# Where a layer kernel turns its tokens, stages its weights, and computes its output gate

**Profile.** How to read it: one execution, slowest core, us unless ns; L and a number is a source line. 1 busy time by engine, 2 the same in 40 slices (tenths; PEclk the granted TensorE clock), 3 DMA queues, 4 the chain that set the end, 5 groups by cost and what they waited for, 6 DMA issues and landing times. The chain is left out here.

```text
span 1538.2 us, 13860 instructions; the slowest of 8 cores (1520.0 to 1538.2 us)
## 1 busy us (share of the span) xinstructions
PE 912.9 (59%) x4506; PEld 623.7 (41%) x4506; DVE 760.7 (49%) x935; ACT 296.2 (19%) x455; POOL 401.9 (26%) x317
## 2 busy tenths in 40 slices
PE   1597578888898968598774999998820000000005
PEld 0154445555656756467553788862310000000001
DVE  4432235464545653455451120002259988677786
ACT  4212323333323432121112222111100000000001
POOL 0112320212114102111000000000136768687650
PEclk9688689989998979788885989898865555555555
DMA  8997287575857360655452444669999999999994
GB/s 266 341 339 248 92 279 264 183 246 195 276 189 249 122 227 28 206 177 189 139 159 96 158 170 161 208 223 335 344 332 343 334 341 340 339 341 336 341 341 160
DMA packets 78775, 371.42 MB, mean 241 GB/s; under 512 B 9816, under 2 KB 16792, under 8 KB 50096
## 3 DMA queue, kind: packets, MB, share of 16 engines
q1 hardware_dynamic: 56784, 228.41, 44.2%
q0 software_dynamic: 18432, 134.23, 25.6%
q10 hardware_dynamic: 3488, 7.90, 1.3%
HBM read 360.51 MB, written 9.99 MB: 241 GB/s over the span
## 5 line engine op out<-in xcount | busy, mean ns | idle before, releaser
L1527 PE MATMUL p_rows<-x_own,twice_identity 64*64 64x512 f32 x8 | 7.8, 1080 | 354.6 <-DVE h L1659 354.6
L1407 POOL DMA_INDIRECT ring<-in_u,expert x64 | 116.0, 1812 | 353.2 <-PE p_rows L1478 286.7
L119 PE MATMUL p_unit<-h_hi,unit_high 128*128 128x512 f32 x384 | 176.5, 460 | 18.9 <-PEq L468 6.8
L1624 DVE SCALAR_TENSOR_TENSOR mod_scale<-ring,h 128x2048 f32<-128x2048 f32 x64 | 146.7, 2293 | 34.5 <-DMA ring<-in_u,expert 29.4
L120 PE MATMUL p_unit<-h_lo,unit_high 128*128 128x512 f32 x384 | 162.0, 422 | 0.0
L121 PE MATMUL p_unit<-h_hi,unit_low 128*128 128x512 f32 x384 | 160.9, 419 | 0.0
L1407 POOL DMA_INDIRECT ring<-in_v,expert x64 | 145.6, 2275 | 51.3 <-DVE mod_gate L1659 19.8
L176 DVE SCALAR_TENSOR_TENSOR mod_acc<-ada,c_act,mod_acc 128x1024 f32<-128x1024 f32 x75 | 100.7, 1343 | 105.7 <-DMA ada<-in_w_ada 103.4
L1527 PEld LDWEIGHTS p_rows<-x_own,twice_identity 64*64 64x64 f32 x8 | 1.1, 202 | 360.2 <-issue 360.2
L119 PEld LDWEIGHTS p_unit<-h_hi,unit_high 128*128 128x128 f32 x384 | 81.3, 212 | 85.5 <-issue 70.6
L99 DVE TENSOR_TENSOR unit_low<-unit_raw,unit_high 128x2048 fp32r<-128x2048 f32 x24 | 55.7, 2323 | 105.6 <-ACT unit_high L93 105.6
(11 more groups left out here) (290 smaller groups left out, 1701.2 us busy)
## 6 DMA issues: line engine op xcount, KB each, us to landing
ada<-in_w_ada SPq DMA_DIRECT2D x80, 512.0 KB, 5.0
ada_stage<-in_w_ada SPq DMA_DIRECT2D x32, 1024.0 KB, 14.1
unit_raw<-in_w_head SPq DMA_DIRECT2D x24, 1024.0 KB, 8.2
light<-in_w_light SPq DMA_DIRECT2D x48, 512.0 KB, 6.5
value_weights<-in_w_iv SPq DMA_DIRECT2D x32, 512.0 KB, 4.7
ring<-in_w_out SPq DMA_DIRECT2D x16, 1024.0 KB, 7.2
ring<-in_w_query SPq DMA_DIRECT2D x16, 1024.0 KB, 30.8
ada_0b<-in_w_ada SPq DMA_DIRECT2D x24, 512.0 KB, 4.1
```

The costliest lines, as they stand in the source:

```text
L119: mm(dst, hi[:, w], tok(k.h_hi, kt), start=kt == 0, stop=False)
L1407: nc.gpsimd.indirect_dma_start(ring[row_place(n)][:], None, dram[table], bass.IndirectOffsetOnAxis(expert[:, pick:pick + 1], 0)).then_inc( ...
L1624: v.scalar_tensor_tensor(products[:], ring[row_place(pick)][:], 1.0, h2[:], ALU.mult, ALU.mult, accum_out=pre[:, pick:pick + 1]).then_inc( ...
```

**Old kernel.**

- median of 3 runs: 1546.64 us (1542.11 to 1564.18)
- profiled execution: 1539.7 us, span 1538.2 us
- `opening`: 0 to about 191 us
- `gates_and_weights`: about 191 to 620 us; in 191 to 300 us TensorE is busy 90.08 of 109 us at a granted clock of 0.91 of full speed, DMA share 0.72
- `keys_and_weights`, `weighted_sums`: from 620 us; in 790 to 860 us TensorE is busy 42.67 of 70 us at 0.70, DMA share 0.29
- experts: 1060 to 1538 us: DMA share 0.95, 325 GB/s
- TensorE, whole span: busy 912.9 us (59%)

**Computes.**

```python
h  = rmsnorm(x, norm1_g) * (1.0 + sc1) + sh1          # shift, scale from silu(c) @ w_ada + b_ada
hc = rmsnorm(ctx, norm1_g) * (1.0 + csc1) + csh1
q, zf, zb, i, g, dq, dk, dv = split(h @ w_in)          # eight parts of 1024 columns; the same of hc
# recurrent heads (8 of 128): f = lb + (1 - lb) * sigmoid(z), key = 1 - f, both directions
o  = recurrence(silu(q), f_fwd, i) + recurrence(silu(q), f_bwd, i, reversed)
hg = rmsnorm(o) * hg_norm_g * silu(g)
# differential attention (8 heads): softmax(q1 k1) - lam * softmax(q2 k2), rotary positions
da = subln((p1 - lam * p2) @ dv)
x  = x + g1 * (concat(hg, da) @ w_out)
x  = x + g2 * peer(rmsnorm(x) * (1.0 + sc2) + sh2)     # 8 * 16 experts of 16384 for each token
return rmsnorm(x, final_norm_g)
```

**Modification.**

- The 16 turnings of tokens leave `opening` and go into `gates_and_weights`, at steps 1, 3 and 5 of each head's eight, with one buffer for the sum and one for the turned tile, each awaited before the next. The store to `ht` goes with them.
- Unit weights are loaded and split in halves of 512 KB: five raw buffers and three high buffers of half a unit, in place of three and two of a whole unit.
- In `gates_and_weights` four of the six light groups stay, one load in every second step after the first four; the second modulation has four buffers for two; levels of the recurrence are made a head at a time rather than in pairs.
- The output gate's two light groups move to the end of `keys_and_weights` (16 loads through the modulation's buffers, of which there are three for two), and their folding and activation into `weighted_sums`.
- The first modulation has six buffers for five.

```diff
-RAWS = 3
+RAWS = 5
...
+HALVES = [(n, j) for j in range(2) for n in range(OPENING_UNITS)] + [(n, j) for n in range(OPENING_UNITS, HEAD_UNITS) for j in range(2)]
+HALF = UNIT // 2
+HIGHS = 3
...
+def load_half(sp, k, dram, m):
...
+    if m >= RAWS:
+        sp.wait_ge(k.z["used"], m - RAWS + 1)
+    n, j = HALVES[m]
+    sp.dma_start(k.raw[m % RAWS][:], dram["w_head"][n, :, j * HALF:(j + 1) * HALF]).then_inc(k.raw_in[m % RAWS], 16)
...
+def split_high(nc, act, k, m):
...
+    act.wait_ge(k.raw_in[m % RAWS], 16 * (m // RAWS) + 16)
+    if m >= HIGHS:
+        act.wait_ge(k.z["used"], m - HIGHS + 1)
+    nc.scalar.activation(k.hi[m % HIGHS][:], k.raw[m % RAWS][:], ACT.Copy).then_inc(k.z["hi"], 1)
...
@@ opening
-STAGES = 5
+STAGES = 6
...
                 for t in range(4):
                     shifted(4 * q + t)
-                    if q == 3 and t < 2:
-                        keep_turned(10 + t)
...
-            for t in range(12, KT):
-                keep_turned(t)
-            split_high(nc, act, k, 2)
-            act.wait_ge(kz["used"], 1)
+            split_high(nc, act, k, 4)
+            act.wait_ge(kz["used"], done_with(0))
...
             turn_row(MOD1_CHUNKS - 1)
-            for t in range(8, 12):
-                turn_tokens(t)
             step(3, 0)
-            turn_tokens(12)
             step(3, 1)
-            for t in range(13, KT):
-                turn_tokens(t)
...
@@ gates_and_weights
-LIGHT_GROUPS = 6
+QUERY_GROUPS = 4
 LIGHT_STAGES = 2
-LIGHTS_AT = [2] * 4 + [1] * (8 * (LIGHT_GROUPS - 1))
+LIGHTS_AT = [2] * 4 + [1, 0] * (8 * (QUERY_GROUPS - 1))
 LIGHTS_AT += [0] * (GATE_STEPS - len(LIGHTS_AT))
+TURNS_AT = {8 * (t // 3) + 1 + 2 * (t % 3): t for t in range(KT)}
...
-        st, acc, bias, mrow = [sb(f"ada2_{s}", [P, WIDE]) for s in range(2)], sb("mod2_acc", [P, WIDE]), sb("mod2_bias", [1, WIDE]), sb("mod2_row", [1, 512])
+        st, acc, bias, mrow = [sb(f"ada2_{s}", [P, WIDE]) for s in range(4)], sb("mod2_acc", [P, WIDE]), sb("mod2_bias", [1, WIDE]), sb("mod2_row", [1, 512])
...
             for b in range(GATE_STEPS):
                 n, q = OPENING_UNITS + b // 4, b % 4
-                for l in lights_at(b + 1):
-                    load_light(l)
-                if q == 1:
-                    load_unit(sp, k, dram, n + 2)
-                load_wide(b + 1)
...
+                if q % 2 == 0:
+                    load_half(sp, k, dram, half_of(n, q // 2) + 4)
+                for l in lights_at(b):
+                    if l + LIGHT_STAGES < 8 * QUERY_GROUPS:
+                        load_light(l + LIGHT_STAGES)
+                load_wide(b + 2)
...
+            whole_tokens(0)
             for h in range(HEADS):
                 keys(h)
                 decayed(h)
-                if h % 2:
-                    exponents(h // 2)
+                if 3 * h + 1 < KT:
+                    whole_tokens(3 * h + 1)
+                exponents(h)
+                for t in (3 * h + 2, 3 * h + 3):
+                    if t < KT:
+                        whole_tokens(t)
...
+            def keep_turned(t):
+                act.wait_ge(z["turn"], t + 1)
+                if t:
+                    act.wait_ge(z["turned_out"], 16 * t)
+                a(turned[:], S[:, 0:TOK], ACT.Copy).then_inc(z["turned"], 1)
+                act.wait_ge(z["turned"], t + 1)
+                act.dma_start(dram["ht"][t], turned[:]).then_inc(z["turned_out"], 16)
...
+            def turn_tokens(b):
+                t, h = TURNS_AT[b], b // 8
+                pe.wait_ge(z["whole"], t + 1)
+                if t:
+                    pe.wait_ge(z["turned"], t)
+                if h:
+                    pe.wait_ge(z["col"], h)
+                for n in range(TT):
+                    last = nc.tensor.transpose(S[:, n * P:(n + 1) * P], whole[:, n * P:(n + 1) * P], k.ident[:])
+                last.then_inc(z["turn"], 1)
...
@@ keys_and_weights
+GATE_GROUPS = 2
+GATE_LIGHTS = 8 * GATE_GROUPS
+GATE_LIGHTS_AT = {24: range(0, 5), 25: range(5, 11), 26: range(11, GATE_LIGHTS)}
...
+            for l in range(GATE_LIGHTS):
+                i = KT * wide.groups + l
+                if l < len(st):
+                    sp.wait_ge(z["acc"], 17 * wide.groups)
+                else:
+                    sp.wait_ge(z["l_used"], l - len(st) + 1)
+                sp.dma_start(st[i % len(st)][:], dram["w_light"][QUERY_GROUPS + l // 8, :, l % 8 * LIGHT:(l % 8 + 1) * LIGHT]).then_inc(s_a[i % len(st)], 16)
...
+            def gate_light(l):
...
+                for t in range(2):
+                    kt, side = 2 * (l % 8) + t, slice(t * OWN, (t + 1) * OWN)
+                    last = mm(M[side, :], own[:, kt], st[i % len(st)][:, t * 512:(t + 1) * 512], start=kt < 2, stop=kt >= KT - 2)
+                last.then_inc(z["l_used"], 1)
...
-                if b == 0:
+                if b == 1:
                     prepare()
                 if b - 1 in ROTATED_AT:
                     maxima(ROTATED_AT[b - 1])
+                    weights(ROTATED_AT[b - 1])
                 if b in ROTATED_AT:
                     sines(ROTATED_AT[b])
-                products = wide.at(b)
-                for i in products[:1]:
-                    wide.product(nc, dve, k, z, st, s_a, acc, bias, z["bias_in"], i)
-                if b - 1 in ROTATED_AT:
-                    weights(ROTATED_AT[b - 1])
-                for i in products[1:]:
+                for i in wide.at(b):
                     wide.product(nc, dve, k, z, st, s_a, acc, bias, z["bias_in"], i)
...
@@ weighted_sums
+            def fold_gates():
+                pe.wait_ge(z["dup_in"], 32)
+                for h in range(HEADS):
+                    last = mm(U[:, h * OWN:(h + 1) * OWN], k.gate_rows[:, h // 4, h % 4 * P:(h % 4 + 1) * P], dup[:], start=True, stop=True)
+                last.then_inc(z["part"], 1)
```

More of the change, by code:

```diff
@@ L207, in opening @@
         row = [sb(f"mod_row{s}", [P, 512]) for s in range(2)]
-        turned = [sb(f"turned{s}", [P, TOK]) for s in range(2)]
         sums = sb("rstd_row", [P, TOK])
@@ L218, in opening @@
         ss_lat, ss_ctx = S[:, 0:SEQ], S[:, SEQ:TOK]
-        names = "small small_too c_sig c_act c_wide ones sq sqd ss ln rstd mod_used row col mod gain g h_hi h_lo whole turn turned gamma_in lb"
+        names = "small small_too c_sig c_act c_wide ones sq sqd ss ln rstd mod_used row col mod gain g h_hi h_lo gamma_in lb"
         z = {n: sem("p1_" + n) for n in names.split()}
-        s_x, s_in, s_out = ([sem(f"p1_{n}{s}") for s in range(w)] for n, w in (("x_in", 4), ("ada_in", STAGES), ("turned_out", 2)))
+        s_x, s_in = ([sem(f"p1_{n}{s}") for s in range(w)] for n, w in (("x_in", 4), ("ada_in", STAGES)))
         block = ctx.enter_context(nc.Block())
@@ L241, in _ @@
                 if i in (3, 4):
[L242 to L246, removed]
+                    load_half(sp, k, dram, 2 * (i - 3))
+                    load_half(sp, k, dram, 2 * (i - 3) + 1)
+                if i == 24:
+                    load_half(sp, k, dram, 4)
+            for m in range(5, 7):
+                load_half(sp, k, dram, m)
         @block.gpsimd
@@ L300, in _ @@
             a(sums[:], sums[:], ACT.Exp, scale=-0.5).then_inc(z["rstd"], 1)
-            for n in range(OPENING_UNITS):
-                split_high(nc, act, k, n)
+            for m in range(3):
+                split_high(nc, act, k, m)
             copy_row(0)
@@ L372, in _ @@
                 add_squares(t)
-            for n in range(OPENING_UNITS):
-                split_low(nc, dve, k, n)
+            for m in range(3):
+                split_low(nc, dve, k, m)
             for q in range(4):
@@ L381, in _ @@
                     low(4 * q + t)
-            split_low(nc, dve, k, 2)
+                if q == 2:
+                    split_low(nc, dve, k, 3)
+            split_low(nc, dve, k, 4)
         @block.tensor
         def _(pe):
-            mm, tr = nc.tensor.matmul, nc.tensor.transpose
+            mm = nc.tensor.matmul
             pe.wait_ge(z["c_wide"], 1)
@@ L416, in step @@
                 quarter_of_unit(nc, pe, k, u, q)
[L418 to L427, removed]
             sum_squares()
@@ L479, in gates_and_weights @@
         kd = (sb("decayed_min", [P, MINT]), sb("decayed_maj", [P, TOK + 1]))
-        lf_own, cum_o, key_o = sb("log_own", [P, 2, OWN]), sb("cum_own", [P, 2, 2, OWN + 1]), sb("key_own", [P, 2, 2, OWN])
+        lf_own, cum_o, key_o = sb("log_own", [P, 2, OWN]), sb("cum_own", [P, 2, 1, OWN + 1]), sb("key_own", [P, 2, 1, OWN])
         tail, qi = sb("decay_tail", [P, 3]), sb("query_decayed", [P, 2, OWN])
-        lev, diag = sb("levels", [P, LEVELS, 2, 2 * OWN]), sb("diag_key", [P, 2, OWN])
+        lev, diag = sb("levels", [P, LEVELS, 2, OWN]), sb("diag_key", [P, 1, OWN])
         masks, prod = sb("level_masks", [OWN, LEVELS + 1, OWN]), sb("masked", [OWN, (LEVELS + 1) * OWN])
[L484 to L487, removed]
+        share = sb("recurrence_weights", [P, SHARE])
```

(72 more changed lines are left out.)

240 lines of the change are left out of this document (117 added, 123 removed).

**Outcome.** The kernel now needs 5.2% less time.

The changed kernel took 1464.43 us (median; 1460.35 to 1466.15) beside 1545.74 us for the kernel before in the same measurements: ratio 0.9478, 95% interval 0.9447 to 0.9508, so 81 us less. The profiled execution has a span of 1464.2 us. Where one of a kernel's executions was some per cent longer, with one die's cores at a lower clock, the medians here include it and the ratios leave it out.

What follows compares the result with a forecast made beforehand. Up to about 860 us TensorE's ordered program was taken to carry the path, the experts waiting behind. Opening -14, gates' stage -30, keys' stage +14 and -12, folding +2 give -40 us: 1506 us, range 1475 to 1536 us.

Steps and rivals of the forecast that it cites:

- 35 us off for light loads spaced out: Gates' stage: TensorE waits 45.4 us for light loads; two buffers and a load every second step take 35 us off.
- 20 us for a third of their matmuls: Gates' stage: a third of the light matmuls leaves, 58.8 / 3 = 20 us off.
- 25 us back for turnings and waits: Gates' stage: 16 turnings add 15 us, new waits about 10 us; net for the stage 30 us off.
- The turnings cost 15 us and about 10 us of waits: Gates' stage: 16 turnings at 0.84 us or more; waits for the turned copy, GpSimd's sums and levels per head.
- The opening: 14 us off: Opening: without turnings, trailing transposes and store go, and copies no longer delay the low parts; 14 us off.
- 14 us on for the gate's loads: Keys' stage: 16 light loads at the end through three buffers, about 22 us, 8 hidden behind the last head's chain.
- 12 us off for the rotated key: Keys' stage: 26.5 us of waits for the rotated key shrink as VectorE waits less for modulation loads; 12 us off.
- The folding adds 2 us to the weighted sums: Stage after the keys' stage: the folding moved there adds 2 us.
- The strongest way to the other side: Turnings chain GpSimd, TensorE, ScalarE and a store; 3 us blocked each, gate's loads 3 us each: gain gone, 1560 us.

**Why the prediction was wrong.**

The main cause of the 81 us is the number of buffers through which the second modulation's weights are loaded: four for two in the gates' stage and three for two in the keys' stage. With the four put back to two, the changed kernel's gates' stage took 420.3 us rather than 391.5 (time ratio to the kernel before 0.968 rather than 0.948); with the three put back to two, its keys' stage took 246.6 us rather than 203.9 (ratio 0.981). Each was put back alone; the two losses add up to 72 us of stage time. From the other side, the kernel before with half-sized weight buffers, and in their room these modulation buffers, took 1486.03 us (ratio 0.967), while half-sized weight buffers alone gave 0.997. So about 51 us come from buffers with nothing moved (57 us off the two stages' times); the rest needs other parts of the change beside them.

- *The gates' stage: 35 us off for light loads spaced out, 20 us for a third of their matmuls, 25 us back for turnings and waits, net 30 us off.* The net was near (35.6 us off), but by a wrong path. With all six light groups put back at one load a step the stage was only 5.5 us longer; with four groups at every step 4 us by the stage's time (10 to 12 us by the timed runs). The wait for light loads did fall, 45.4 to 14.8 us, but with two modulation buffers it stays low too (13.7 us), and the stage loses 28.8 us all the same. The step that failed is the reading of the waits: the prediction took TensorE's largest wait for the limit of this stage and put the four modulation buffers at nothing. Spacing, priced at 35 us, was worth 4 to 12; the buffers 28.8.
- *The turnings cost 15 us and about 10 us of waits.* Right: with the turnings put back in the opening the gates' stage was 26.3 us shorter. 15.1 us are their matmuls. About 10 us are idle time of TensorE, about 50 us with them (mean of eight cores, in the kernels that differ from the changed one only by five first-modulation buffers for six, or by two modulation buffers in the keys' stage) and 40.3 without; which waits these are is not settled, those for GpSimd's sums being 4.9 us on one core and 11.4 on another.
- *The opening: 14 us off.* Mis-sized; it was 25.8 us. Nine of the sixteen turnings came after the last modulation product. The copies of the first five, 0.81 us each with waits of up to 3.08 us for their transposes, stood in ScalarE's program ahead of and among the shifts from which the low parts are made, and with the turnings before them gone the modulation's last product came 5.7 us earlier. Without them the wait for the low parts ended 17.2 us earlier (153.65 rather than 170.90 us). The prediction counted the turnings behind the last step and of those ahead of it at most the 5.78 us that TensorE was seen to wait, a wait that did not change (6.11 us). It also took the 6.40 us before the next stage for the change of stage; most of it was the last turned tile's copy (0.81 us) and the split of the next weights that waited behind it (1.91 and 2.29 us), and 0.58 us is left. A sixth buffer for the first modulation had no part in it: with five the opening took 163.1 us rather than 163.6.
- *The keys' stage: 14 us on for the gate's loads, 12 us off for the rotated key.* The first term measured about 21 us (the stage took 182.4 us without them and 203.9 with). The second, what the third buffer gives, was mis-sized by three times: 36.5 us in the kernel before with halves and buffers, 42.7 us in the changed kernel, where the gate's loads use the same buffers. The wait for the rotated key fell as forecast, from 26.5 to 15.1 us; left out were TensorE's other waits behind VectorE and the loads, and its slower matmuls (below). Net 9 us off rather than 2 on.
- *The folding adds 2 us to the weighted sums.* It did not show: 191.8 us rather than 193.6, within what untouched stages vary.
- *The strongest way to the other side, a chain of single buffers that blocks TensorE for 3 us at each turning,* did not come: TensorE waited for GpSimd's sums 4.9 us over all sixteen. With two modulation buffers in that stage it waited 25.1 us ahead of the turnings, but for VectorE.

Why so much for one buffer can be worked out from rows of before. A modulation load of 512 KB landed 5.0 us after its issue (median), and its product took 1.34 us. With two buffers a load starts only after the product two places earlier, so the loads go at no better than (5.0 + 1.34) / 2 = 3.2 us each. The gates' stage asks for two at six steps of every twelve, 6.3 us, beside a step of 427 / 64 = 6.7 us. In the keys' stage the loads landed in 4.1 and 4.4 us (the medians of its two buffers), which gives 2.8 us each; it asks for three at its first four steps of each group, 8.4 us, beside a step of 213 / 27 = 7.9 us. With a third buffer the bound there is 1.9 us, three loads in 5.6 us. So the modulation paced VectorE, VectorE's program is in order, and what TensorE needed from it (the decayed query, the rotated key) stood behind products. The sum is an estimate and gives the order of the two stages, not their microseconds. The Trainium skill advises to double-buffer so that DMA and compute overlap ("Trainium Kernel Development and Optimization", Best Practices); this case's trace shows two buffers that did not reach: VectorE waited 103.4 us with two and 21.1 us with four.

Part of the third buffer's gain in the keys' stage shows as clock. With two modulation buffers in the keys' stage the same 798 matmuls were busy 186.2 us at a granted clock of 0.81, with three 167.5 us at 0.92: of 45 us on that core 27 were idle time and 19 slower matmuls. The Trainium skill ties the array's clock to how busy the engine has lately been ("TensorE: Matmul & The Clock Gate", What's actually happening); by that rule idle time is paid for a second time, and the trace of this stage agrees (62.8 us of idle time beside 36.1). That the stage would be longer by all of the 19 us is not shown: in the gates' stage the same program took 391.5 us at a mean clock of 0.91 and 391.0 at 0.93.

Left open: the gates' stage takes 406.5 us with the buffers alone and 365.2 us with all of the change but the turnings. Fewer light groups and their spacing explain 5.5 us of these 41, if they are worth without the turnings what they were with them: with all six groups at one load a step and the turnings there too, the stage took 397.0 us, still 9.5 us less than with the buffers alone. The other 36 us (an estimate, 406.5 - 397.0 + 26.3) lie in what no run tried alone: levels made for each head rather than in pairs, the place of the light loads in the queue, and the gate's folding moved out of the stage.

**What to carry to other kernels.**

Look at what each engine with an in-order program waits for, also one that is busy half the time: if it stands before a load, everything that others need from it stands behind. For each stream of loads compare (landing time + use) / buffers with the time in which the program asks for the next one; where the two are close, try one more buffer before moving work about; here it was worth more. And price a move in the stage that receives it: here 25 us left one stage and 26 us arrived in the next, but smaller weight buffers, which gave no time by themselves, made the room for what did.

**What the runs showed of the hardware that was not expected.**

In the keys' stage TensorE's granted clock was lower where its idle time was longer: 0.92 with 36.1 us of idle time in 203.6 us, 0.81 with 62.8 us in 249.0 us, for the same matmuls. But a lower clock did not always lengthen a stage: in the changed kernel's gates' stage it was 0.88 to 0.94 by core, 0.91 on average, and the same stage in two other runs took the same time at 0.93. The loads' landing time grew with the number of buffers, and so of loads in flight: the modulation's median in the gates' stage was 5.0 to 5.3 us in the three kernels with two buffers and 6.8 to 8.4 us in those with four. VectorE waited less all the same (103.4 us before, 21.1 changed), as the buffers cover it.
